# Value pages behind the key tiles: four in a row in place of one behind every second contraction step

## The chip, the cores and the metric

The kernel runs on all 8 cores of one Trainium2 chip, one program per core and no traffic between them. What counts is the device time of one execution on the slowest core, in microseconds (us); the median of several executions is given. A core has TensorE (matrix products), VectorE, ScalarE, GpSimd and SyncE; the profile calls them PE, DVE, ACT, POOL and SP, and PEld is the loading of weights into PE.

## The reference, cut to what matters

One inference step of a two-layer decoder: a pooling mixer, then attention with forgetting, for a prompt of 1024 tokens and for 8 samples of 4 new tokens each. Each sample also attends to 4096 past positions, kept in a cache of 128-row pages. The part that this case touches is the attention of the sample to its past, with P = 4096:

```python
def fox_sample(h, ck_pool, cv_pool, cl_pool, page_table, w_in, b_f, w_out):
    q, k, v, z, logf = fox_project(h, w_in, b_f)
    kp = ck_pool[page_table].reshape(B, P, N_HEADS, HEAD_DIM).astype(k.dtype)
    vp = cv_pool[page_table].reshape(B, P, N_HEADS, HEAD_DIM).astype(v.dtype)
    ...
    k_all = jnp.concatenate([kp, k], axis=1)
    v_all = jnp.concatenate([vp, v], axis=1)
    ...
    o = fox_attend(q, c_new, qpos, k_all, c_all, kpos, v_all)   # softmax(scores) @ v_all
    y = (o * jax.nn.silu(z)).astype(h.dtype) @ w_out
    return y, k, v, logf
```

A core holds one sample and 128 rows of the prompt. For its sample it multiplies 32 value pages of 128 x 1024 numbers (512 KB each) by the softmax weights, and sums the products.

## The kernel before

Every engine runs a program written out by hand, and the order of the work is the order in which these programs are written. Three stages matter here.

**Key tiles.** `key_tile(key, n, f)`, for f = 0 to 7, computes 128 channels of the prompt's keys. It has 8 contraction steps; a step is `row_step`, nine matmuls at L794 (the weights split in a high and a low part `w_hi`, `w_lo`, the rows `hl` too, three blocks of 344 or 340 columns). When a tile is through, VectorE moves it to `k_all` (L1551). The weights of tile f + 2 are loaded by SP when tile f is through, since two buffers take turns; ScalarE makes `w_hi` (L638) and POOL `w_lo` (L547) of them.

**Value pages.** `sample_page(p)` (L929) multiplies page p: four matmuls of 128 x 256 values by 16 columns of weights each, put on four separate groups of 32 columns of the array (`tile_position=(0, 32 * j)`), and all pages add up in one PSUM bank. The key tiles' and the prompt's matmuls use the whole array, or halves. In the tiles f = 2 to 7 one page follows every odd step k, four to a tile, 24 in all (`PAGES_FROM` = 2, `PAGES_A_TILE` = 4, `TILE_PAGES` = 24). In tile f = 2 some transposes of the softmax weights (`sample_turn`) stand at the steps 1, 3 and 5 also.

**Heads.** Then come the prompt's heads in a loop over f = 0 to 8: scores (L1023, L1030, L1031) of two heads, transposes (L1066), and the products with the values (L1082). `pages_beside(f)` gives the pages that stand in iteration f, two each from page `TILE_PAGES` on (`PAGES_A_HEAD` = 2): 24 and 25 in f = 0, and so on to 30 and 31 in f = 3. `LAST_PAGES`, the last iteration with pages (3), sets where the sample's last steps stand: `sample_last` in the iteration behind it, a transpose of the sample's output one further.

**How pages come.** POOL runs `page_rows(p)` (L618), an indirect DMA of the page into one of 8 buffers `v_pg`. `PAGE_SLOT` names the buffer; in the order listings below buffer 0 is v_pg_171, up to buffer 7, v_pg_178. A page whose buffer was used before waits on `pe_pv`, until PE has multiplied the page before it in that buffer. Buffers 5, 6 and 7 lie on rows `hl` that the last key tile reads, so their first pages wait for that tile. At the same moment SP issues what waited for the same tile: a chunk of the output weights, the prompt's values and keys (`out_v`, `out_k`), then four more chunks of weights. POOL's program issues pages 0 to 4, and for each f from 2 on forms `w_lo` of key tile f + 1 and then issues pages 5 + 4(f - 2) to 8 + 4(f - 2); behind the loop stand the rest, and the low parts of the output weights.

Of the kernel before, what the change touches and what calls it, by code (L numbers as in the profile page):

```python
# [28 lines left out]
KT = DM // P  # L29
# [13 lines left out]
PAGES_FROM, PAGES_A_TILE, PAGES_A_HEAD = 2, 4, 2  # L43
# [120 lines left out]
def page_slots():  # L164


    slot = [p % 5 for p in range(20)] + [0, 1, 4, 0, 1, 4, 5, 6, 7, 0, 1, 5]
    seen, turn, before = {}, [], []
    for p, at in enumerate(slot):
        earlier = seen.setdefault(at, [])  # L170
        turn.append(len(earlier))
        before.append(earlier[-1] if earlier else None)
        earlier.append(p)
    return slot, turn, before


PAGE_SLOT, PAGE_TURN, PAGE_BEFORE = page_slots()
LOW_PAGES = 1 + max(p for p in range(PAGES) if PAGE_SLOT[p] in (2, 3))
TILE_PAGES = (KT - PAGES_FROM) * PAGES_A_TILE


def chunk_width(c):
# [33 lines left out]
def build(nc, x_t, state_t, weights, small_w, b_forget, consts, pad, cache_k, cache_v, cache_logf, pages, pages_gu,  # L216
# [3 lines left out]
    with ExitStack() as ctx:  # L220
# [207 lines left out]
        def wait_done(eng, key):  # L428

            eng.wait_ge(tile_done[TILE[key][0]], TILE[key][1] + 1)  # L430
# [19 lines left out]
        def pages_beside(f):  # L450

            first = TILE_PAGES + PAGES_A_HEAD * f
            return range(min(first, PAGES), min(first + PAGES_A_HEAD, PAGES))

        LAST_PAGES = (PAGES - TILE_PAGES - 1) // PAGES_A_HEAD
        assert NEW_AT <= LAST_PAGES < KT - 2
# [9 lines left out]
        def turned_rows(o):  # L466

            return s_sb[:, 2 * o:2 * o + 2, :, :].rearrange("p u h k -> p (u h k)").rearrange("p (g c q) -> p g c q", g=4, q=NQ)
# [71 lines left out]
        def gpsimd_program(pool):  # L540
            def low(n):

                if n in VECTOR_LOWS:
                    return
                s, width = SLOT[n], chunk_width(CH[n])
                pool.wait_ge(act_wh, n + 1)
                nc.gpsimd.tensor_tensor(w_lo[s][:, 0:width], w_raw[s][:, 0:width], w_hi[s][:, 0:width].bitcast(F32),  # L547
                                        ALU.subtract).then_inc(pool_wl, 1)
# [56 lines left out]
            def page_rows(p):  # L605
                at = PAGE_SLOT[p]
                if PAGE_BEFORE[p] is not None:
                    pool.wait_ge(pe_pv, PAGE_BEFORE[p] + 1)
                elif at < 4:

                    wait_done(pool, ("v", 3, "t", 2))
                elif at == 4:

                    pool.wait_ge(pe_qk, QUADS)
                else:

                    wait_done(pool, ("k", 0, KT - 1))
                pool.indirect_dma_start(v_pg[at][:, :], None, v_rows,  # L618
                                        bass.IndirectOffsetOnAxis(ap=v_idx[:, p:p + 1], axis=0)).then_inc(v_full[at], 16)
# [4 lines left out]
            for f in range(PAGES_FROM, KT):  # L624
                if f + 1 < KT:
                    low(CH_AT["k", 0, f + 1])
                for p in range(PAGES_A_TILE):
                    page_rows(5 + PAGES_A_TILE * (f - PAGES_FROM) + p)
            for p in range(5 + TILE_PAGES, PAGES):
                page_rows(p)  # L630
            for n in range(CH_AT["w", 0, 0], len(CH)):
# [150 lines left out]
        def tensor_program(pe):  # L782
            def tile_start(key):
                half, n = TILE[key]
                if n:

                    pe.wait_ge(tile_free[half], n)
                return half
# [11 lines left out]
            def row_step(half, n, high, low, nk, k, at=0, step=P):  # L800

                c, s = slice(at + step * k, at + step * k + P), SLOT[n]
                return three([half_ps(half)[:, b, 0:width] for b, (_, width) in enumerate(BLOCKS)], w_hi[s][:, c], w_lo[s][:, c],
                             rows(high, k), rows(low, k), k == 0, k == nk - 1)
# [105 lines left out]
            def sample_turn(o):  # L910

                if o == 0:
                    pe.wait_ge(act_e, 2)
                else:
                    pe.wait_ge(act_st, o)
                for i in range(4):
                    mm = nc.tensor.transpose(aux[:, P * i:P * i + P], s_sb[:, 2 * o + i // 2, i % 2, :], ident)
                mm.then_inc(pe_st, 1)

            def sample_page(p):  # L920
                if p % TURN_PAGES == 0:
                    pe.wait_ge(act_st, p // TURN_PAGES + 1)
                if p == 0:

                    pe.wait_ge(dve_s, QUADS)
                pe.wait_ge(v_full[PAGE_SLOT[p]], 16 * (PAGE_TURN[p] + 1))
                for j in range(4):
                    c = 8 * (2 * (p // 4 % 2) + j // 2) + 4 * (j % 2)
                    mm = nc.tensor.matmul(b7[32 * j:32 * j + 16, 0:256],  # L929
                                          turned_rows(p // 8)[:, p % 4, c:c + 4, :].rearrange("p c q -> p (c q)"),  # L930
                                          v_pg[PAGE_SLOT[p]][:, 256 * j:256 * j + 256], start=p == 0, stop=p == PAGES - 1,
                                          tile_position=(0, 32 * j))
                mm.then_inc(pe_pv, 1)

            def key_tile(key, n, f):

                half = tile_start(key)
                for k in range(KT):
                    mm = row_step(half, n, h_hi, h_lo, KT, k)
                    if k == KT - 1:  # L940
                        mm.then_inc(tile_done[half], 1)
                    if f == PAGES_FROM and k in (1, 3, 5):
                        sample_turn((k + 1) // 2)
                    if f >= PAGES_FROM and k % 2:
                        sample_page(PAGES_A_TILE * (f - PAGES_FROM) + k // 2)
                if f == PAGES_FROM - 1:
                    sample_turn(0)

            pe.wait_ge(dve_cst, 1)
            for n, c in enumerate(CH):  # L950
# [5 lines left out]
                if c == ("u", 0, 0):  # L956

                    first, second = tile_start(c), tile_start(("u", 0, 1))
# [737 lines left out]
        with nc.Block() as block:  # L1696

            @block.sync
            def _(sp):
                sync_program(sp)  # L1700

            @block.gpsimd
            def _(pool):
                gpsimd_program(pool)

            @block.scalar
            def _(act):
                scalar_program(act)

            @block.tensor  # L1710
            def _(pe):
                tensor_program(pe)

            @block.vector
            def _(dve):
                vector_program(dve)
# [85 lines left out]
```

## Time and profile before

| | |
|---|---|
| time, median of 3 runs (lowest to highest) | 1081.39 us (1080.92 to 1081.43) |
| the profiled execution: its time, its span on the slowest core (core 1) | 1083.24 us, 1081.4 us |
| spans of the 8 cores in it | 1071.8 to 1081.4 us |
| PE busy, share of the span | 1019.6 us, 94% |
| DVE, ACT, POOL busy | 52%, 19%, 31% |
| DMA, mean over the span | 86 GB/s |
| chain of work that ended last, share of PE | 81% |

A span runs from the first to the last instruction of a core. The chain that ended last is followed back from the last instruction, at each step to what released it. All times within the run are counted in us from the start of the core's span. In the timeline a row is a run of like instructions: start, duration, engine, line, operation, output and inputs; matmuls overlap, so the time that a run takes is read from its start to the start of the next row, and not from its duration. "x8" on a row of L929 is one page: each of its four matmuls is recorded twice.

### The profile page before, as it was taken

How to read it: one execution, taken by the hardware profiler on the slowest of the kernel's cores; microseconds unless marked ns; L12 is line 12 of the kernel's file. 1: busy time of each engine (PE TensorE's matmuls, PEld its weight loads, DVE VectorE, ACT ScalarE, POOL GpSimd, SP SyncE). 2: the span in 40 equal slices, each digit the busy share in tenths (PEclk: the TensorE clock that was granted, in tenths of full speed). 3: DMA queues.
4: the chain of work that ended last, by engine and by line, in shares of the span. 5: the costliest groups of instructions: out<-in, count | busy, mean ns of one | idle time of the engine just before them, and what ended most of it. 6: DMA issues, size and time to landing. Idle time of an engine off the chain costs nothing.

```text
span 1081.4 us, 16222 instructions; the slowest of 8 cores (1071.8 to 1081.4 us)
## 1 busy us (share of the span) xinstructions
PE 1019.6 (94%) x7258; PEld 964.0 (89%) x7258; DVE 566.2 (52%) x794; ACT 204.4 (19%) x258; POOL 331.6 (31%) x185
## 2 busy tenths in 40 slices
PE   5989999999999999999999999987899999999987
PEld 4889999999999999999999999887799998885556
DVE  5896335482326583336693337456566530014675
ACT  5301101102110102111001117134100011003542
POOL 6611213212213213122113126345355514422221
PEclk9999999999999999999999999697999999999999
DMA  8002111112121012121011122064176633558210
GB/s 256 30 30 68 40 41 58 50 30 69 31 59 59 30 31 67 30 75 43 30 49 49 30 71 69 1 193 159 51 248 225 226 111 125 188 173 224 71 40 21
DMA packets 29023, 93.29 MB, mean 86 GB/s; under 512 B 3413, under 2 KB 5749, under 8 KB 28794
## 3 DMA queue, kind: packets, MB, share of 16 engines
q1 hardware_dynamic: 19194, 58.22, 17.4%
q0 software_dynamic: 9328, 33.84, 10.1%
q8 instruction: 57, 0.93, 0.4%
q10 hardware_dynamic: 432, 0.19, 0.1%
q14 instruction: 12, 0.10, 0.0%
HBM read 90.04 MB, written 2.20 MB: 85 GB/s over the span
## 4 chain that ended last, share of the span: by engine, by line
PE 81%; DVE 12%; issue 1%; DMA 1%; ACT 1%; DVEq 0%
PE ps L794 61%; PE ps L870 3%; PE ps L871 3%; PE ps L872 3%; PE ps L823 3%; PE ps L1023 2%; DVE hl L1190 2%; PE ps L929 2%; PE ps L906 2%; DVE pp_nm L1586 1%; PE ps L1066 1%; PE ps L1031 1%; DVE x L1298 1%; DMA w_raw<-in_weights 1%; DVE t L1260 1%
## 5 line engine op out<-in xcount | busy, mean ns | idle before, releaser
L547 POOL TENSOR_TENSOR w_lo<-w_raw,w_hi 128x1024 fp32r<-128x1024 f32 (+2 forms) x98 | 223.0, 2284 | 602.2 <-ACT w_hi L638 602.0
L794 PE MATMUL ps<-hl,w_hi 128*128 128x344 f32 (+1 forms) x1920 | 359.8, 323 | 18.9 <-DVE hl L1190 13.4
L794 PEld LDWEIGHTS ps<-hl,w_hi 128*128 128x128 f32 x1920 | 311.9, 189 | 31.1 <-issue 28.0
L794 PE MATMUL ps<-hl,w_lo 128*128 128x344 f32 (+1 forms) x960 | 204.0, 320 | 0.4 <-issue 0.4
L638 ACT CAST w_hi<-w_raw 128x1024 fp32r<-128x1024 f32 (+2 forms) x105 | 101.6, 974 | 467.4 <-DMA w_raw<-in_weights 467.3
L794 PEld LDWEIGHTS ps<-hl,w_lo 128*128 128x128 f32 x960 | 161.3, 188 | 0.8 <-issue 0.8
L1298 DVE TENSOR_TENSOR x<-x,ps 128x1032 f32<-128x1032 f32 x64 | 78.6, 1229 | 71.8 <-PE ps L794 71.4
L870 PE MATMUL ps<-w_hi,hl 128*128 128x256 f32 (+1 forms) x288 | 85.6, 297 | 5.0 <-DVE hl L1190 4.6
L871 PE MATMUL ps<-w_lo,hl 128*128 128x256 f32 (+1 forms) x288 | 84.1, 292 | 0.0
L872 PE MATMUL ps<-w_hi,hl 128*128 128x256 f32 (+1 forms) x288 | 83.9, 291 | 0.0
L794 PE MATMUL ps<-y_hi,w_hi 128*128 128x344 f32 (+1 forms) x384 | 81.2, 320 | 2.5 <-DVE t L1285 1.6
L794 PE MATMUL ps<-y_lo,w_hi 128*128 128x344 f32 (+1 forms) x384 | 81.1, 320 | 0.0
L794 PE MATMUL ps<-y_hi,w_lo 128*128 128x344 f32 (+1 forms) x384 | 81.0, 319 | 0.0
L1279 DVE TENSOR_TENSOR t<-ps,r_bc 128x1032 f32<-128x1032 f32 x16 | 19.7, 1232 | 93.7 <-PE ps L794 93.7
L794 PEld LDWEIGHTS ps<-y_hi,w_hi 128*128 128x128 f32 x384 | 63.7, 188 | 3.3 <-issue 1.8
L794 PEld LDWEIGHTS ps<-y_hi,w_lo 128*128 128x128 f32 x384 | 64.1, 188 | 0.0
L794 PEld LDWEIGHTS ps<-y_lo,w_hi 128*128 128x128 f32 x384 | 63.9, 188 | 0.0
L870 PEld LDWEIGHTS ps<-w_hi,hl 128*128 128x128 f32 x288 | 56.7, 197 | 7.6 <-issue 4.7
L679 ACT ACTIVATE t<-t 128x1032 f32<-128x1032 f32 x16 | 17.1, 1068 | 240.4 <-DVE t L1279 240.4
L872 PEld LDWEIGHTS ps<-w_hi,hl 128*128 128x128 f32 x288 | 56.9, 198 | 0.0
L871 PEld LDWEIGHTS ps<-w_lo,hl 128*128 128x128 f32 x288 | 56.8, 197 | 0.0
L1285 DVE SCALAR_TENSOR_TENSOR t<-ps,par,t 128x1032 f32<-128x1032 f32 x16 | 20.7, 1293 | 68.4 <-PE ps L794 68.4
(222 smaller groups left out, 1277.9 us busy)
## 6 DMA issues: line engine op xcount, KB each, us to landing
w_raw<-in_weights SPq DMA_DIRECT2D x86, 512.0 KB, 6.0
x<-in_x_t SPq DMA_DIRECT2D x8, 516.0 KB, 13.9
w_raw<-in_weights SPq DMA_DIRECT2D x16, 256.0 KB
s_sb<-decay SPq DMA_DIRECT2D x1, 1024.0 KB, 8.9
w_raw<-in_weights SPq DMA_DIRECT2D x2, 408.0 KB
out_k<-k_all SPq DMA_DIRECT2D x1, 528.0 KB, 20.6
out_y<-out_g SPq DMA_DIRECT2D x2, 264.0 KB, 2.2
k_raw<-in_cache_k,k_idx POOLq DMA_INDIRECT x32
```

The costliest lines, as they stand in the source:

```text
L547: nc.gpsimd.tensor_tensor(w_lo[s][:, 0:width], w_raw[s][:, 0:width], w_hi[s][:, 0:width].bitcast(F32), ALU.subtract).then_inc(pool_wl, 1)
L638: nc.scalar.copy(w_hi[s][:, 0:width], w_raw[s][:, 0:width]).then_inc(act_wh, 1)
L794: mm = nc.tensor.matmul(out, w, a[b], start=first and i == 0, stop=last and i == 2)
L823: mm = nc.tensor.matmul(ps[:, 3 * half, 0:2 * OWN].rearrange("p (h t) -> p h t", h=2), w[:, c], both(k), start=k == 0 and w is w_hi[s], st ...
L870: nc.tensor.matmul(out, high, w_hi[s][:, c], start=k == 0, stop=False)
L871: nc.tensor.matmul(out, high, w_lo[s][:, c], start=False, stop=False)
L872: mm = nc.tensor.matmul(out, low, w_hi[s][:, c], start=False, stop=k == KT - 1)
L906: mm = nc.tensor.matmul(b7[32 * cg:32 * cg + 32, PAGE * hh:PAGE * hh + PAGE], q_bd[:, i, :], kt[:, i, :], start=j == 0, stop=j == 3, tile_ ...
L929: mm = nc.tensor.matmul(b7[32 * j:32 * j + 16, 0:256], turned_rows(p // 8)[:, p % 4, c:c + 4, :].rearrange("p c q -> p (c q)"), v_pg[PAGE_ ...
L1023: nc.tensor.matmul(ps[:, score_bank(r) + b, :], q_t[rows, f, 0:P], k_all[rows, f, 512 * b:512 * b + 512], start=True, stop=False, tile_pos ...
L1190: V.scalar_tensor_tensor(h_lo[:, k, :], x[:, k, :], par[:, W_G + KT * n + k:W_G + KT * n + k + 1], h_hi[:, k, :].bitcast(F32), ALU.mult, A ...
L1298: freed(V.tensor_tensor(row, row, half_ps(TILE[key][0]), ALU.add), key)
```

## The change

In `key_tile` the page behind every odd step is gone. Behind the whole tile stand the pages that the new `pages_behind(f)` names: four for f = 2 to 6, three for f = 7. `TILE_PAGES` falls from 24 to 23, so page 23 moves to the heads, every pair there begins with an odd page, and page 31 stands alone in iteration 4; `LAST_PAGES` becomes 4. Pages 22 to 31 get other buffers. POOL's loop follows `pages_behind`.

```diff
-    slot = [p % 5 for p in range(20)] + [0, 1, 4, 0, 1, 4, 5, 6, 7, 0, 1, 5]
+    slot = [p % 5 for p in range(20)] + [0, 1, 4, 5, 6, 7, 0, 1, 5, 6, 7, 0]
...
-TILE_PAGES = (KT - PAGES_FROM) * PAGES_A_TILE
+TILE_PAGES = (KT - PAGES_FROM) * PAGES_A_TILE - 1
+
+
+def pages_behind(f):
+
+    first = PAGES_A_TILE * (f - PAGES_FROM)
+    return range(max(first, 0), min(first + PAGES_A_TILE, TILE_PAGES))
...
-                for p in range(PAGES_A_TILE):
-                    page_rows(5 + PAGES_A_TILE * (f - PAGES_FROM) + p)
+                for p in pages_behind(f):
+                    page_rows(5 + p)
...
                     if f == PAGES_FROM and k in (1, 3, 5):
                         sample_turn((k + 1) // 2)
-                    if f >= PAGES_FROM and k % 2:
-                        sample_page(PAGES_A_TILE * (f - PAGES_FROM) + k // 2)
+                for p in pages_behind(f):
+                    sample_page(p)
```

The new lines move what stands behind them by 6: L929 becomes L935, L794 becomes L800, L618 becomes L624.

**PE, in key tile f = 3.** Before, the end of step 5, page 6 behind it, and the start of step 6:

```order
L794 MATMUL ps<-hl,w_hi_93 128x344 x2
L794 MATMUL ps<-hl,w_hi_93 128x340
L794 MATMUL ps<-hl,w_lo_101 128x344 x2
L794 MATMUL ps<-hl,w_lo_101 128x340
L929 MATMUL ps<-v_pg_172,s_sb 16x256 x4
L794 MATMUL ps<-hl,w_hi_93 128x344 x2
```

After, the last step of the same tile, its four pages, and the first step of tile 4:

```order
L800 MATMUL ps<-hl,w_lo_101 128x344 x2
L800 MATMUL ps<-hl,w_lo_101 128x340
L935 MATMUL ps<-v_pg_175,s_sb 16x256 x4
L935 MATMUL ps<-v_pg_171,s_sb 16x256 x4
L935 MATMUL ps<-v_pg_172,s_sb 16x256 x4
L935 MATMUL ps<-v_pg_173,s_sb 16x256 x4
L800 MATMUL ps<-hl,w_hi_96 128x344 x2
```

The pages 4 to 7 stood one by one between steps, and stand in one row now.

**POOL, the last page loads.** Before (pages 21 to 31; `tile_done0` is the end of the last key tile, `pe_pv` a page multiplied):

```order
L618 DMA v_pg_172<-in_cache_v,v_idx 128x1024 [waits pe_pv]
L618 DMA v_pg_175<-in_cache_v,v_idx 128x1024 [waits pe_pv]
L618 DMA v_pg_171<-in_cache_v,v_idx 128x1024 [waits pe_pv]
L618 DMA v_pg_172<-in_cache_v,v_idx 128x1024 [waits pe_pv]
L618 DMA v_pg_175<-in_cache_v,v_idx 128x1024 [waits pe_pv]
L618 DMA v_pg_176<-in_cache_v,v_idx 128x1024 [waits tile_done0]
L618 DMA v_pg_177<-in_cache_v,v_idx 128x1024 [waits tile_done0]
L618 DMA v_pg_178<-in_cache_v,v_idx 128x1024 [waits tile_done0]
L618 DMA v_pg_171<-in_cache_v,v_idx 128x1024 [waits pe_pv]
L618 DMA v_pg_172<-in_cache_v,v_idx 128x1024 [waits pe_pv]
L618 DMA v_pg_176<-in_cache_v,v_idx 128x1024 [waits pe_pv]
```

After (pages 21 to 31):

```order
L624 DMA v_pg_172<-in_cache_v,v_idx 128x1024 [waits pe_pv]
L624 DMA v_pg_175<-in_cache_v,v_idx 128x1024 [waits pe_pv]
L624 DMA v_pg_176<-in_cache_v,v_idx 128x1024 [waits tile_done0]
L624 DMA v_pg_177<-in_cache_v,v_idx 128x1024 [waits tile_done0]
L624 DMA v_pg_178<-in_cache_v,v_idx 128x1024 [waits tile_done0]
L624 DMA v_pg_171<-in_cache_v,v_idx 128x1024 [waits pe_pv]
L624 DMA v_pg_172<-in_cache_v,v_idx 128x1024 [waits pe_pv]
L624 DMA v_pg_176<-in_cache_v,v_idx 128x1024 [waits pe_pv]
L624 DMA v_pg_177<-in_cache_v,v_idx 128x1024 [waits pe_pv]
L624 DMA v_pg_178<-in_cache_v,v_idx 128x1024 [waits pe_pv]
L624 DMA v_pg_171<-in_cache_v,v_idx 128x1024 [waits pe_pv]
```

The three loads that wait for the last key tile are those of pages 26, 27 and 28 before, and of pages 23, 24 and 25 now.

**PE, first iteration of the heads.** Before, from the last page of the key tiles to the pages 24 and 25 (more scores stand where rows are left out):

```order
L929 MATMUL ps<-v_pg_171,s_sb 16x256 x4
L1023 MATMUL ps<-k_all,q_t 128x512
L1031 MATMUL ps<-ckq,st_all 128x512
...
L1090 MATMUL ps<-k_all,q_n 32x4 x8
L929 MATMUL ps<-v_pg_172,s_sb 16x256 x4
L929 MATMUL ps<-v_pg_175,s_sb 16x256 x4
```

After, from the pages 20 to 22 to the pages 23 and 24:

```order
L935 MATMUL ps<-v_pg_171,s_sb 16x256 x4
L935 MATMUL ps<-v_pg_172,s_sb 16x256 x4
L935 MATMUL ps<-v_pg_175,s_sb 16x256 x4
L1029 MATMUL ps<-k_all,q_t 128x512
L1037 MATMUL ps<-ckq,st_all 128x512
...
L1096 MATMUL ps<-k_all,q_n 32x4 x8
L935 MATMUL ps<-v_pg_176,s_sb 16x256 x4
L935 MATMUL ps<-v_pg_177,s_sb 16x256 x4
```

The pair of the first iteration now reads the buffers 5 and 6.

## Rows read from the trace of the kernel before

**Rows 1.** The page: busy time of each engine over the span.

```profile
PE 1019.6 (94%) x7258; PEld 964.0 (89%) x7258; DVE 566.2 (52%) x794; ACT 204.4 (19%) x258; POOL 331.6 (31%) x185
```

**Rows 2.** Cores: span and mean granted clock of three of them.

```profile
core 1: 1081.4 us, clock 0.980
core 2: 1080.4 us, clock 0.979
core 3: 1079.4 us, clock 0.982
```

**Rows 3.** Timeline of core 1, PE: key tile 1, two steps without pages.

```profile
885.65 1.11 PE L794 MATMUL ps<-hl,w_hi 128*128 128x344 f32 x6
...
888.49 1.12 PE L794 MATMUL ps<-hl,w_hi 128*128 128x344 f32 x6
```

**Rows 4.** Timeline of core 1, PE: key tiles 2 and 3, two steps between two pages.

```profile
906.76 0.63 PE L929 MATMUL ps<-v_pg,s_sb 128*16 128x256 f32 x8
907.31 1.21 PE L794 MATMUL ps<-hl,w_hi 128*128 128x344 f32 x6
...
910.35 0.62 PE L929 MATMUL ps<-v_pg,s_sb 128*16 128x256 f32 x8
```

**Rows 5.** Timeline of core 1, DVE: where it takes key tiles 2 and 7.

```profile
906.87 1.24 DVE L1551 TENSOR_TENSOR k_all<-ps,r_bc 128x1032 f32<-128x1032 f32 x1 [14.09 <-PE ps L794]
...
978.40 1.23 DVE L1551 TENSOR_TENSOR k_all<-ps,r_bc 128x1032 f32<-128x1032 f32 x1 [10.88 <-PE ps L794]
```

**Rows 6.** Timeline of core 1, PE: the pair of pages in head iteration 1.

```profile
992.75 1.06 PE L929 MATMUL ps<-v_pg,s_sb 128*16 128x256 f32 x16
993.74 1.10 PE L1066 MATMUL ps<-con,p_p 128*128 128x128 f32 x8
```

**Rows 7.** Tile v_pg, core 4, window 930:945: a burst of four loads, issue and landing.

```profile
L618 POOL DMA_INDIRECT v_pg<-in_cache_v,v_idx x4: 936/938/952, 937.6 to 941.5; - x4
DMA to landing us min/median/max: 4.3/7.3/8.4
```

**Rows 8.** Timeline of core 1, POOL: the loads of pages 25, 26 and 27.

```profile
975.65 0.94 POOL L618 DMA_INDIRECT v_pg<-in_cache_v,v_idx  x1 [2.64 <-PE ps L929]
978.63 0.94 POOL L618 DMA_INDIRECT v_pg<-in_cache_v,v_idx  x1 [2.05 <-PE ps L794]
979.84 0.94 POOL L618 DMA_INDIRECT v_pg<-in_cache_v,v_idx  x1 [0.27 <-issue]
```

**Rows 9.** Tile v_pg, core 1, window 979.5:980: landing of page 27.

```profile
DMA to landing us min/median/max: 12.0/12.0/12.0
```

**Rows 10.** Tile v_pg, core 3, window 977.6:977.9: the same load there.

```profile
L618 POOL DMA_INDIRECT v_pg<-in_cache_v,v_idx x1: 937/937/937, 977.7 to 977.7; - x1
...
DMA to landing us min/median/max: 10.0/10.0/10.0
```

**Rows 11.** Timeline of core 3, PE: the pair of pages in head iteration 0.

```profile
982.85 1.04 PE L929 MATMUL ps<-v_pg,s_sb 128*16 128x256 f32 x16
```

**Rows 12.** Timeline of core 1, PE: page 23, then the pair 24 and 25.

```profile
978.29 0.62 PE L929 MATMUL ps<-v_pg,s_sb 128*16 128x256 f32 x8
...
984.95 1.04 PE L929 MATMUL ps<-v_pg,s_sb 128*16 128x256 f32 x16
```

**Rows 13.** Timeline of core 1, SP: its DMAs behind the last key tile.

```profile
978.39 0.33 SPq L490 DMA_DIRECT2D w_raw<-in_weights  x1
...
980.34 11.77 SPq L490 DMA_DIRECT2D w_raw<-in_weights  x4
```

**Rows 14.** Windows, core 1: length, busy us of five engines, granted clock, DMA share, GB/s.

```profile
982.00:997.00 15.00, 14.67 (x117) 7.11 (x117) 9.92 (x24) 5.73 (x14) 2.81 (x3) 1.00 1.02 273
```

**Rows 15.** The same view around an idle TensorE further ahead in the run.

```profile
744.40:748.00 3.60, 0.24 (x2) 0.03 (x1) 3.53 (x4) 0.00 (x0) 2.95 (x1) 0.99 1.01 372
748.00:749.90 1.90, 0.01 (x1) 0.04 (x1) 1.76 (x7) 0.12 (x1) 0.00 (x0) 0.50 0.78 285
749.90:754.80 4.90, 4.90 (x22) 4.90 (x23) 1.58 (x7) 2.28 (x4) 2.37 (x1) 0.50 0.06 16
754.80:757.00 2.20, 2.20 (x20) 2.20 (x19) 1.79 (x4) 1.26 (x2) 0.85 (x1) 1.00 0.64 229
```

## The prediction

> **What bounds the kernel now.** I read the page's engine shares first: PE is busy 94% of the span, no other engine above 52% [rows 1]. So time on PE counts, and on the slowest core, core 1 with 1081.4 us [rows 2]. Then the timeline of PE in the key tiles: two contraction steps and one page repeat without a hole. From the end of tile 2 to that of tile 7 pass 978.40 - 906.87 = 71.53 us, 14.31 us a tile [rows 5], while DVE only waits for PE there. The reader is to see that starts follow each other, so whatever one page costs on PE is paid in full. Last the loads: POOL's timeline, when a page's buffer is free, when it is issued, when it lands, against when PE wants it.
>
> **What a page costs.** Two steps without a page take 888.49 - 885.65 = 2.84 us [rows 3], two steps with one page 910.35 - 906.76 = 3.59 us [rows 4]; by tiles it is (14.31 - 4 x 2.84) / 4 = 0.74 us a page, which I take. The page's own run is 907.31 - 906.76 = 0.55 us [rows 4], so about 0.19 us more lie in the neighbours, before and behind the page, where PE goes from the whole array to four column groups and back. Two pages in a row take 993.74 - 992.75 = 0.99 us [rows 6], so the second adds 0.99 - 0.55 = 0.43 us (0.44 by the rounded rows). A group of n pages costs 0.31 + 0.43 n us: 0.31 once a group, wherever it stands.
>
> **Grouping.** Before there are 24 single pages in the tiles and 4 pairs in the heads, 28 groups. After there are 6 groups in the tiles and 5 in the heads (23 and 24, up to 29 and 30, and 31 alone), 11 groups. The number of pages is the same, so 17 groups x 0.31 = 5.3 us go from PE. Page 31 alone in iteration 4 is in this sum, as a group of its own. A lower end: if only the page's own fill went (0.55 - 0.43 = 0.12 us a group) and the neighbours kept their 0.19, it would be 17 x 0.12 = 2.0 us. I take 5.3, since the steps of rows 3 show what steps cost with nothing between them. I know of no reason for more than 5.3 here.
>
> **Loads in the key tiles.** They are bunched now: the first pages of a group are issued when the group before is multiplied, POOL's issues 1.21 us apart [rows 8]. The first page of each group has been loaded ahead; the next three are issued some 0.7, 1.9 and 3.1 us after the start of the group before. The last of them is wanted one tile later: 8 x 1.42 + 0.31 + 4 x 0.43 = 13.4 us, and 3 x 0.43 = 1.3 us more for the pages ahead of it. Bursts of four there landed in 4.3 to 8.4 us [rows 7], so it is there at 3.1 + 8.4 = 11.5 us against 14.7 us. No wait. The weights of the next tile but one are issued at the same moment, by SP, ahead of the pages, and have a whole tile to arrive; `w_lo` on POOL stands behind four page issues (4.8 us) as before. DVE's wait for 19 multiplied pages in iteration 6 now ends behind the tile's end, one tile before its result is wanted. These cost nothing.
>
> **Loads at the heads.** Here is the loss. The pair of iteration 0 was 24 and 25, in buffers that multiplied pages had freed; page 25 was issued at 975.65 [rows 8], 9.3 us ahead of the pair at 984.95 [rows 12]. Now the pair is 23 and 24, in buffers 5 and 6, which are free only when tile 7 is through. Page 23 takes the place in POOL's queue and in time of today's page 26 (issued at 978.63), page 24 that of today's page 27 (979.84) [rows 8]. Today's page 27 landed 12.0 us later, at 991.8 [rows 9], since SP issues its own transfers from 978.39 on, the last four of them held up for 11.77 us [rows 13], and the 16 DMA engines are full from 982 to 997 [rows 14]. Counted from the end of tile 7, PE would want page 24 at: today's start of the pair, 984.95, plus two pages more behind tile 7 (0.86), plus page 23 (0.43) = 986.2. The stall is 991.8 - 986.2 = 5.6 us on core 1. On core 3 the same load was issued at 977.7 and landed after 10.0, at 987.7 [rows 10]; wanted at 982.85 + 1.29 = 984.1 [rows 11], a stall of 3.6 us. I take 5.0 on core 1: the burst is the same, but page 25 was still on its way as it began, and is not now. Behind page 24 the third load of the burst is wanted only an iteration later, some 7 us after the stall, when it has long landed. DVE and ACT run ahead during the stall, but what they wait for next comes from PE, so nothing is won back.
>
> **The clock.** PE stands nearly idle for some 5 us there, with page 23 somewhere between. Further ahead in the run PE was idle from 744.4 to 749.9; the granted clock fell to 0.50 (of the two levels 1.2 and 2.4 GHz, the lower) at 748.0 and stayed there until 754.8, 4.90 us into the work. Those 4.90 us held 22 matmuls where at full clock 2.20 us held 20 [rows 15]: 2.5 us lost. The ends are nothing (no fall) and 2.5 x 6.8 / 4.9 = 3.5 us, if all 6.8 us of such a low stretch fall on work; I take 1.8, between them and below the 2.5 of that row, since page 23 breaks the idle time here.
>
> **Sum.** -5.3 + 5.0 + 1.8 = +1.5 us on core 1. The profiled execution took 1083.24 us with a span of 1081.4, 1.8 us around it; the median is 1081.39, about as long as that span. So the median goes to 1081.39 + 1.5 = 1082.9 us, and the span of a profiled execution to about 1082.9 too. Core 2 stands 1.0 us below core 1, core 3 2.0 [rows 2], and get the same grouping, so core 1 stays the slowest or changes with core 2 for less than 1 us.
>
> **The rivals.**
> (a) No stall: the pages land as in the key tiles. There the first two of a burst needed about 4.3 to 7.3 us [rows 7]; page 23 would land at 983 to 986 and page 24 at 984 to 987, just when wanted. What speaks against it is the 12.0 of rows 9 in this very place. It gives 1081.4 - 5.3 = 1076.1. The Trainium skill, page "DMA: Bandwidth & Descriptors", section "Anatomy of one DMA — SWDGE (gpsimd) path", fits such a DMA by 2.0 us plus the bytes over 436 GB/s; by that, as an estimate, a 512 KB page takes 3.2 us, both pages are in time, and the change is worth its whole gain. By that rule the time is that of (a); rows 9 and 14 show the queue full instead, and I trust them.
> (b) A shorter stall, as core 3's 3.6 to 5.0 us, and no fall of the clock: -5.3 + 3.6 = -1.7 to -0.3, so 1079.7 to 1081.1. For it speaks that page 23 cuts the idle time in two.
> (c) Slower: the fall comes in full. Place: the scores of iteration 1. Price: stall 5.6 and clock 3.5, less 5.3, is +3.8, so 1085.2; with the 2.0 of the lower end for the grouping in place of 5.3 it would be 1088.5. It decides from the point where stall and clock together pass 7.5 us (5.3 and the 2.2 of a measurable loss). That the slowest of eight cores counts, each with its own landing, speaks for it.
> (d) The grouping buys only the fills (2.0), stall 3.6 and no fall of the clock: +1.6, inside the forecast.
>
> **How the numbers follow.** The forecast 0.36, (a) 0.13, (b) 0.20, (c) 0.26, (d) 0.05. What a measurement of this kernel can tell from no change is about 0.2%, 2.2 us: faster is below 1079.2, slower above 1083.6. Faster: (a) and a part of (b), 0.20. Slower: (c) and the upper part of the forecast, 0.36. Within: 0.44. The range 1077.8 to 1085.7 leaves out most of (a) and the far end of (c), together 0.2. Both signs hold much of the chance; the forecast's own range is 1081.5 to 1084.
>
> **What would show it.** In the changed kernel: DVE takes key tiles 13.4 us apart in place of 14.3 (else the grouping is mis-sized, or pages are waited for in the tiles); a run of four pages of 1.84 us; PE idle before page 23 or 24 behind the first scores, released by the page's DMA, 3.6 to 5.6 us; the landing of that burst's second load at 10 to 12 us; granted clock 0.50 behind it. If PE has no hole there the loads were not as late as today's 26 and 27, and the time is near 1076. If it has a hole in the tiles, or a second one in iteration 1, the time is above 1085.

## The result and the profile after

The changed kernel takes 1088.47 us (median of 6 runs, 1086.72 to 1095.13) against 1081.41 us for the kernel before beside it; the ratio on record is 1.0055, interval [1.0033, 1.0077] (the medians alone would give 1.0065). It is slower by about half a per cent. The prediction said 1082.9 us and 1085.7 us at most. A second measurement, on another chip, gave 1.007 [1.0043, 1.0097]. Some executions, whatever the kernel, show some cores at a lower granted clock (0.81 in the profiled ones) for long stretches and are some per cent longer; the ratios leave those out, and in the profiled one of g3, which is of that kind, these stretches ended over 60 us before the heads.

The profiled execution took 1087.64 us. Its head line, the busy times that answer to [rows 1], and below them the spans of two cores ([rows 2]; the slowest is core 6 now):

```profile
span 1085.8 us, 16222 instructions; the slowest of 8 cores (1073.1 to 1085.8 us)
PE 1020.7 (94%) x7258; PEld 967.7 (89%) x7258; DVE 566.6 (52%) x794; ACT 204.4 (19%) x258; POOL 330.1 (30%) x185
```

```profile
core 1: 1081.1 us, clock 0.975
...
core 6: 1085.8 us, clock 0.974
```

The page hides the change: PE's busy time grew by 1 us, and the slowest core is another one. So I cut each core's span at three marks of PE's timeline: the first transposes of the softmax weights, at the end of key tile 1, the first scores, and the first output product (`y_own`). On core 6 these are 887.20, 968.85 and 1062.61.

| us | up to the key tiles with pages | these tiles | heads | output |
|---|---|---|---|---|
| before, all cores | 881.6 to 891.4 | 87.50 | 79.3 | 23.2 to 23.5 |
| after, core 1 | 887.6 | 81.65 | 88.59 | 23.3 |
| after, core 6 | 887.2 | 81.65 | 93.76 | 23.2 |
| after, the other six | 880.8 to 887.4 | 81.65 | 87.4 to 93.3 | 23.2 to 23.6 |

The first column isn't touched by the change; it differs by some us between cores and between executions of one kernel. The tiles gained 5.85 us on every core, the heads lost 8 to 14.5.

**The tiles gained.** DVE's timeline on core 6, where it takes key tiles 2 and 7, answers to [rows 5]: 67.04 us for five tiles, 13.41 a tile in place of 14.31. PE's timeline there, with a run of four pages, 942.47 - 940.62 = 1.85 us, and no step that waits:

```profile
900.50 1.23 DVE L1557 TENSOR_TENSOR k_all<-ps,r_bc 128x1032 f32<-128x1032 f32 x1 [11.87 <-PE ps L800]
...
967.54 1.23 DVE L1557 TENSOR_TENSOR k_all<-ps,r_bc 128x1032 f32<-128x1032 f32 x1 [9.67 <-PE ps L800]
```

```profile
940.62 1.92 PE L935 MATMUL ps<-v_pg,s_sb 128*16 128x256 f32 x32
942.47 1.22 PE L800 MATMUL ps<-hl,w_hi 128*128 128x344 f32 x6
```

**The heads lost it.** The same timeline of PE at the pages 23 and 24. Before the first page PE stood for 4.43 us, before the second for 0.53 more, both released by a page's DMA. The scores of iteration 0 start 1.51 us apart (970.33, 971.84); those of iteration 1, the same work, 2.73 us apart (982.12, 984.85):

```profile
970.33 1.12 PE L1029 MATMUL ps<-k_all,q_t 64*128 64x512 f32 x2
...
971.84 1.12 PE L1029 MATMUL ps<-k_all,q_t 64*128 64x512 f32 x2
...
979.56 1.05 PE L935 MATMUL ps<-v_pg,s_sb 128*16 128x256 f32 x8 [4.43 <-DMA v_pg<-in_cache_v,v_idx]
981.14 1.05 PE L935 MATMUL ps<-v_pg,s_sb 128*16 128x256 f32 x8 [0.53 <-DMA v_pg<-in_cache_v,v_idx]
982.12 2.07 PE L1029 MATMUL ps<-k_all,q_t 64*128 64x512 f32 x2
...
984.85 2.07 PE L1029 MATMUL ps<-k_all,q_t 64*128 64x512 f32 x2
```

Windows of core 6 (length, busy us of PE, PEld, DVE, ACT, POOL, granted clock, DMA share, GB/s), to be read beside [rows 15]: the clock is 0.50 from 978.0 to 998.4, and between 982 and 994 PE is busy in every microsecond of it:

```profile
973.60:978.00 4.40, 1.53 (x20) 0.44 (x19) 1.42 (x3) 1.21 (x2) 0.09 (x1) 0.99 1.08 261
978.00:982.00 4.00, 1.92 (x16) 0.32 (x16) 3.72 (x13) 1.52 (x5) 0.94 (x1) 0.50 0.99 265
982.00:986.00 4.00, 4.00 (x9) 1.28 (x5) 0.97 (x4) 0.45 (x4) 0.94 (x1) 0.50 0.98 260
986.00:990.00 4.00, 4.00 (x13) 2.45 (x12) 0.58 (x1) 0.59 (x1) 0.00 (x0) 0.50 0.97 283
990.00:994.00 4.00, 4.00 (x5) 0.79 (x3) 1.24 (x2) 0.00 (x0) 0.00 (x0) 0.50 0.99 290
994.00:998.40 4.40, 4.40 (x27) 2.38 (x26) 0.00 (x0) 0.61 (x2) 1.88 (x2) 0.50 0.67 213
998.40:1004.00 5.60, 4.76 (x47) 3.21 (x46) 4.36 (x8) 4.02 (x7) 1.32 (x1) 1.00 0.46 176
```

The first of the two loads was issued at 967.77, and landed 11.7 us later; this is the last line of the view by tile for that load, and it answers to [rows 9]. The second took 12.0.

```profile
DMA to landing us min/median/max: 11.7/11.7/11.7
```

Core by core, the heads are the 79.31 us of before, plus 0.74 for page 31, plus the waits for the pages 23 and 24, plus a rest that I read as the price of the clock:

| core | heads | waits | rest over 80.05 + waits | clock at 0.50 for |
|---|---|---|---|---|
| 0, 1, 2 | 87.41, 88.59, 88.37 | 2.80, 4.18, 3.89 | 4.6, 4.4, 4.4 | 10.2 us |
| 3, 4, 5 | 90.38, 89.68, 90.52 | 5.61, 4.91, 5.36 | 4.7, 4.7, 5.1 | 13.7 us |
| 6, 7 | 93.76, 93.33 | 4.96, 4.87 | 8.8, 8.4 | 20.5 us |

A part of a low stretch lies in the wait, where it costs nothing: on cores 3, 4 and 5 the clock had fallen earlier in the wait, so the longer stretch cost hardly more than on cores 0 to 2. The reading of the rest can be checked: within the low stretch PE was busy for 8.6 to 10.3 us on the cores 0 to 5, and for 18.3 and 17.6 us on 6 and 7. The rest is 0.48 to 0.50 of that busy time on every core, which is what work at half the clock loses.

### The profile page after: what moved, and what is told of

It reads as the page before. It is cut to its first block, busy times and chain, and to the rows that moved or that the text cites. A ratio compares the mean times of both kernels' runs of the same rounds, so it can differ in the third digit from the quotient of the medians.

```text
span 1085.8 us, 16222 instructions; the slowest of 8 cores (1073.1 to 1085.8 us)
## 1 busy us (share of the span) xinstructions
PE 1020.7 (94%) x7258; PEld 967.7 (89%) x7258; DVE 566.6 (52%) x794; ACT 204.4 (19%) x258; POOL 330.1 (30%) x185
## 4 chain that ended last, share of the span: by engine, by line
PE 82%; DVE 10%; DMA 2%; issue 1%; ACT 1%; POOL 0%; DVEq 0%
PE ps L800 62%; PE ps L876 3%; PE ps L877 3%; PE ps L878 3%; PE ps L829 3%; PE ps L1029 2%; DVE hl L1196 2%; PE ps L912 2%; PE ps L935 1%; PE ps L1072 1%; DMA v_pg<-in_cache_v,v_idx 1%; DVE pp_nm L1592 1%; DVE x L1304 1%; PE ps L1037 1%; DMA w_raw<-in_weights 1%
## 5 line engine op out<-in xcount | busy, mean ns | idle before, releaser
L800 PE MATMUL ps<-hl,w_hi 128*128 128x344 f32 (+1 forms) x1920 | 360.9, 324 | 18.7 <-DVE hl L1196 13.1
L800 PEld LDWEIGHTS ps<-hl,w_hi 128*128 128x128 f32 x1920 | 315.7, 191 | 22.6 <-issue 21.3
L800 PE MATMUL ps<-hl,w_lo 128*128 128x344 f32 (+1 forms) x960 | 205.6, 323 | 0.6 <-issue 0.6
L800 PEld LDWEIGHTS ps<-hl,w_lo 128*128 128x128 f32 x960 | 162.9, 190 | 0.7 <-issue 0.5
L800 PE MATMUL ps<-y_hi,w_hi 128*128 128x344 f32 (+1 forms) x384 | 81.3, 320 | 2.9 <-DVE t L1291 1.6
L878 PE MATMUL ps<-w_hi,hl 128*128 128x256 f32 (+1 forms) x288 | 83.1, 289 | 0.0
L800 PE MATMUL ps<-y_lo,w_hi 128*128 128x344 f32 (+1 forms) x384 | 81.1, 320 | 0.0
L800 PE MATMUL ps<-y_hi,w_lo 128*128 128x344 f32 (+1 forms) x384 | 81.0, 319 | 0.0
L1285 DVE TENSOR_TENSOR t<-ps,r_bc 128x1032 f32<-128x1032 f32 x16 | 19.7, 1233 | 93.7 <-PE ps L800 93.6
L800 PEld LDWEIGHTS ps<-y_hi,w_hi 128*128 128x128 f32 x384 | 63.6, 188 | 3.9 <-DVE x L1304 2.1
L800 PEld LDWEIGHTS ps<-y_hi,w_lo 128*128 128x128 f32 x384 | 64.1, 188 | 0.0
L800 PEld LDWEIGHTS ps<-y_lo,w_hi 128*128 128x128 f32 x384 | 63.9, 188 | 0.0
L624 POOL DMA_INDIRECT v_pg<-in_cache_v,v_idx x32 | 31.3, 979 | 81.2 <-PE ps L935 49.9
```

Of the source, the lines that this page charges most:

```text
L624: pool.indirect_dma_start(v_pg[at][:, :], None, v_rows, bass.IndirectOffsetOnAxis(ap=v_idx[:, p:p + 1], axis=0)).then_inc(v_full[at], 16)
L800: mm = nc.tensor.matmul(out, w, a[b], start=first and i == 0, stop=last and i == 2)
L878: mm = nc.tensor.matmul(out, low, w_hi[s][:, c], start=False, stop=k == KT - 1)
```

## The experiments

The theory: the pages 23 and 24 land late only because SP puts 1.5 MB and more into the DMA queues at the same moment, and the idle time behind that drops the clock. Rivals: the bunched pages cost something by themselves; the loss is the full DMA queues slowing the heads; the clock doesn't depend on PE's idle time. Stage figures are of profiled executions, the ratios of the timed runs against the kernel before on the same chip. The front of a core differs from execution to execution, so stages tell these kernels apart more sharply than the ratios do.

**e1_pair_later.** The first pair one iteration later, everything else as changed.

```diff
-            first = TILE_PAGES + PAGES_A_HEAD * f
-            return range(min(first, PAGES), min(first + PAGES_A_HEAD, PAGES))
+            first = TILE_PAGES + PAGES_A_HEAD * (f - 1)
+            return range(min(first, PAGES), min(first + PAGES_A_HEAD, PAGES)) if f else range(0)
-        LAST_PAGES = (PAGES - TILE_PAGES - 1) // PAGES_A_HEAD
+        LAST_PAGES = (PAGES - TILE_PAGES - 1) // PAGES_A_HEAD + 1
```

> The changed kernel, but the heads' iteration 0 has no pages: the pairs 23/24 to 29/30 stand in iterations 1 to 4 and page 31 in 5. Theory 'wait and clock' (all that was lost hangs on the wait for pages 23 and 24, and on the half clock that follows it): they are wanted some 7 to 8 us later than in the changed kernel and have landed, so no wait, no low clock behind the last key tile, and the 5.3 us of the grouping remain: 1076 us. Theory 'bunched loads' (four loads at once, or the grouping itself, cost time somewhere else, or set off the low clock): it stays at or above 1081 us although PE waits for no page.

Measured: ratio 0.9991 [0.997, 1.0011]. Tiles 81.65 on all cores, heads 81.5 to 83.1 us, a wait for a page on one core only (1.2 us), and no low clock directly behind the tiles. The forecast of 1076 us was missed: by its time alone, 1082.1 us, this run fits the rival of the bunched loads. The stages tell the two apart. The tiles keep their whole gain, and the wait of 2.8 to 5.6 us with the long low stretch behind it is gone, so that part of the loss goes with the early pair. But the heads are 1.4 to 3.1 us above 80.05, by a new gap of 1.98 us that is taken up below. On four cores (0, 1, 2, 5) the clock was at 0.50 for 3.4 us behind that gap, and their heads are the long ones, 83.1 us.

**e2_single_late_pair.** The other half alone: the changed kernel's buffers and its pair 23 and 24 in iteration 0, the pages 0 to 22 singly behind odd steps again.

```diff
-                for p in pages_behind(f):
-                    sample_page(p)
+                    if k % 2 and PAGES_A_TILE * (f - PAGES_FROM) + k // 2 in pages_behind(f):
+                        sample_page(PAGES_A_TILE * (f - PAGES_FROM) + k // 2)
```

> The changed kernel's buffers, 23 pages in the tiles and 23/24 in iteration 0 of the heads, but the pages in the tiles stand one by one again behind the odd steps (none behind the last one). Theory 'wait and clock': the grouping's 5.3 us are gone, the wait of 4 to 6 us and the low clock stay: 1088.5 + 5 = 1092 to 1095 us, granted clock 0.50 for 10 to 20 us behind the wait. Theory 'bunched loads': with the loads spread as before it is back near 1081 to 1084 us.

Measured: ratio 1.0126 [1.0105, 1.0147]. Tiles 86.95, heads 88.7 to 94.4. On core 0, PE's timeline:

```profile
984.61 1.12 PE L1029 MATMUL ps<-k_all,q_t 64*128 64x512 f32 x2
...
989.79 1.05 PE L935 MATMUL ps<-v_pg,s_sb 128*16 128x256 f32 x8 [3.37 <-DMA v_pg<-in_cache_v,v_idx]
993.00 1.05 PE L935 MATMUL ps<-v_pg,s_sb 128*16 128x256 f32 x8 [2.16 <-DMA v_pg<-in_cache_v,v_idx]
993.98 2.07 PE L1029 MATMUL ps<-k_all,q_t 64*128 64x512 f32 x2
```

Heads 94.22 = 80.05 + 5.53 of waits + 8.6. The wait and the slow matmuls come with the pair and its buffers, without any grouping. 86.95 - 81.65 = 5.30 us is then what the grouping gives in the tiles for the same 23 pages: 17 fewer groups at 0.31. The low stretches were 10.2 to 20.5 us long on seven cores and 23.9 us on core 3.

**e3_fill.** The changed kernel, with five more matmuls that nobody reads, in front of the pair.

```diff
+                    for _ in range(FILL):
+                        nc.tensor.matmul(turn_b, ident, k_all[:, 0, 0:512], start=True, stop=True)
```

> The changed kernel with five extra matmuls (128 x 512, full array, into a free bank, their result unused) behind the first scores, some 4.3 us of work where PE waits for pages 23 and 24. They do nothing for the output. Theory 'clock' (the idle time drops the clock, and that costs more than the wait): the time until page 24 is the same, the clock stays at 1.00 and 3 to 8 us come back: 1081 to 1083 us. Rival 'wait only' (the low level comes with the transfers or with the kind of work in the heads, not with the idle time): still 1087 to 1089 us and a clock of 0.50.

Measured: ratio 1.0032 [1.0005, 1.0059], with 4.5 us of added work on PE, whose result is thrown away. By the ratios some 2.5 us came back, where 3 to 8 were expected; two cores kept a low stretch. Core 4, PE's timeline, and a window of it:

```profile
967.88 4.56 PE L1131 MATMUL ps<-k_all,con 128*128 128x512 f32 x10
972.37 1.06 PE L936 MATMUL ps<-v_pg,s_sb 128*16 128x256 f32 x16
973.36 1.12 PE L1030 MATMUL ps<-k_all,q_t 64*128 64x512 f32 x2
```

```profile
960.00:975.00 15.00, 15.00 (x87) 5.65 (x86) 7.31 (x19) 3.17 (x9) 6.09 (x7) 1.00 0.87 272
```

The queue is as full as before, but PE isn't idle, and the clock stays at 1.00. The heads here are 84.67 = 80.05 + 4.49 of fill + 0.1. Six of eight cores kept the full clock (with 0 to 2.0 us of waiting left); core 0 still waited 1.84 and was at 0.50 for 6.8 us, core 3 waited 1.04 and was at 0.50 for 13.7 us. With 4.5 us of useless work on PE the heads were 84.6 to 86.9 us long on those six, against 87.4 to 93.8 with the wait in its place.

**e4_sp_holds.** The changed kernel; SP issues what waited for the last key tile only when the pages 23 and 24 are in.

```diff
+                if c == ("w", 0, 1):
+                    wait_done(sp, ("k", 0, KT - 1))
+                    for p in (TILE_PAGES, TILE_PAGES + 1):
+                        sp.wait_ge(v_full[PAGE_SLOT[p]], 16 * (PAGE_TURN[p] + 1))
```

> The changed kernel, but SP issues what waits for the last key tile (weights, out_v, out_k) only when pages 23 and 24 have landed. Theory 'crowded queue' (these two loads need 10 to 12 us because SP's transfers run beside them): they land 4.5 to 6 us after issue, PE waits under 1 us, no low clock, 1076 to 1077 us. Rival 'slow by themselves' (a burst of five indirect loads, or the other cores' traffic, makes them slow): landing stays above 9 us and the time at 1087 to 1089 us.

Measured: ratio 0.9967 [0.9942, 0.9993]. Tiles 81.65, heads 80.04 to 80.07 on seven cores and 80.71 on core 1, which waited 0.46 us. Core 4: the landing of page 23's load, issued at 961.35 (view by tile), the pair in PE's timeline, and SP's transfers, that start at 967.73, 6 us later than they could:

```profile
DMA to landing us min/median/max: 4.5/4.5/4.5
```

```profile
968.40 0.31 PE L1100 MATMUL ps<-k_all,q_n 128*32 128x4 f32 x16
968.55 1.04 PE L939 MATMUL ps<-v_pg,s_sb 128*16 128x256 f32 x16
969.52 1.12 PE L1033 MATMUL ps<-k_all,q_t 64*128 64x512 f32 x2
```

```profile
967.73 0.33 SPq L500 DMA_DIRECT2D w_raw<-in_weights  x1
...
969.67 6.75 SPq L500 DMA_DIRECT2D w_raw<-in_weights  x4
```

Page 24 landed after 5.0 us. On the four cores whose trace has the landings, the two pages needed 4.5 to 6.1 us; in the changed kernel 9.1 to 12.7. Core 1, the one that waited, had page 24 about 7 us after its issue. Without SP's transfers beside them the loads need about half the time or less, and the heads are the 79.31 + 0.74 of the prediction's own terms. The full queue has no price of its own either: it only moved, to 968.5 to 985, where the DMA share is 1.01, and PE runs through it. The hold acts on all eight cores at once, so it doesn't tell whether a core's own SP transfers make its pages late or those of all the cores together.

**f1_after_again** is the changed kernel once more, beside the next three.

> The changed kernel once more, beside the next three on one chip. Both theories expect about +0.5% against the kernel before (1.0033 to 1.0077 earlier). By stage, each core: key tiles 81.65 us, heads 87 to 94, PE waits of 2.8 to 5.6 us for the pages 23 and 24, granted clock 0.50 behind them. It is the yardstick for the others.

Measured: ratio 1.007 [1.0043, 1.0097]; tiles 81.65, heads 88.1 to 93.7, waits 3.3 to 5.1 us, the clock at 0.50 for 10.2 us on three cores and 20.5 us on five.

**f2_before_holds.** The kernel before with the hold alone.

```diff
+                if c == ("w", 0, 1):
+                    wait_done(sp, ("k", 0, KT - 1))
+                    for p in (TILE_PAGES + 2, TILE_PAGES + 3):
+                        sp.wait_ge(v_full[PAGE_SLOT[p]], 16 * (PAGE_TURN[p] + 1))
```

> The kernel before, with only the hold on SyncE: it issues what waits for the last key tile after that tile and after the pages 26 and 27 have landed. Theory A (the crowded queue costs only where PE wants a page out of it): nothing was waited for there before, so the time is that of before, ratio 0.999 to 1.001, stages 87.5 / 79.3 / 23.3 us. Theory B (the held transfers gain by themselves, through less contention or an earlier part of the output stage): faster than before by 2 us or more, and the gain of the changed kernel with the hold was not the grouping's.

Measured: ratio 0.9997 [0.9981, 1.0013]; 87.50, 79.3 and 23.3 us as before. The hold gains nothing by itself; theory A stands.

**f3_four_held.** The hold ahead of the last four chunks only.

```diff
-                if c == ("w", 0, 1):
+                if c == ("w", 0, 2):
```

> The changed kernel, with only the last four chunks of output weights (2 MB) held until the pages 23 and 24 have landed; one chunk, the value rows and the key rows (1.5 MB) still go at the end of the last key tile. Theory A (bytes ahead in the queue decide the landing): 1.5 + 1.0 MB at the 273 GB/s of the full queue is 9 us, so the second page lands after 7 to 9.5 us in place of 12, wait 0 to 3 us, heads 80 to 84 us, time 1076 to 1081 by the scale of 1081.4 for before. Theory B (the four chunks are held up themselves and take no share from the pages): landing and wait as in the changed kernel, heads 87 to 94, time 1087 to 1089.

Measured: ratio 1.007 [1.0044, 1.0097], heads 87.8 to 94.3: as the changed kernel. SP's timeline on core 0 (the four chunks wait until 978.98), and PE's:

```profile
965.94 0.33 SPq L500 DMA_DIRECT2D w_raw<-in_weights  x1
...
966.69 0.34 SPq L536 DMA_DIRECT2D out_v<-v_sb  x1
967.26 0.59 SPq L539 DMA_DIRECT2D out_k<-k_all  x1
978.98 2.35 SPq L500 DMA_DIRECT2D w_raw<-in_weights  x4
```

```profile
976.81 1.06 PE L939 MATMUL ps<-v_pg,s_sb 128*16 128x256 f32 x8 [3.26 <-DMA v_pg<-in_cache_v,v_idx]
978.97 1.05 PE L939 MATMUL ps<-v_pg,s_sb 128*16 128x256 f32 x8 [1.11 <-DMA v_pg<-in_cache_v,v_idx]
```

The two pages landed after 10.6 and 11.4 us, on the same core of f1, with nothing held, after 9.5 and 10.2. My estimate by bytes over bandwidth (7 to 9.5 us) fell: the four chunks take nothing from the pages. What is left is the 1.5 MB that SP issues within 1.5 us of the pages; that alone keeps them late. Which of its three large transfers does it wasn't tried. The Trainium skill, page "DMA: Bandwidth & Descriptors", section "Queues, rings and completion order", says that a DMA engine takes turns between the queues that have work, a packet at a time. The landings fit it in kind: 4.5 to 6.1 us alone, 9.1 to 12.7 beside another queue's work.

**f4_wait_clean.** The hold, and PE waits for page 27 too before the pair, as SP does. Only the page loads are in the queues during that wait.

```diff
-                    for p in (TILE_PAGES, TILE_PAGES + 1):
+                    for p in (TILE_PAGES, TILE_PAGES + 1, 27):
...
+                if f == 0:
+                    pe.wait_ge(v_full[PAGE_SLOT[27]], 16 * (PAGE_TURN[27] + 1))
                 for p in pages_beside(f):
```

> The changed kernel with the hold on SyncE, and PE made to wait, ahead of the pages 23 and 24, for page 27 too (and SyncE with it): one idle stretch of PE with no full queue behind it. From the landings of the kernel with the hold (4.5 to 8.2 us after an issue at about 966.3, PE there at 968.5) the wait is 2.3 to 6 us. Theory A (idle time of PE by itself brings the half clock): granted clock 0.50 for 7 to 20 us behind the wait on the cores that waited 3 us or more, heads 80.05 + wait + 3 to 9 us. Theory B (the low clock in the heads came with the full queue, or the waits split in two): at most one stretch of 3.4 us, heads 80.05 + wait + 0 to 2 us.

Measured: ratio 1.006 [1.004, 1.0079]. Waits of 3.4 and 3.9 us on cores 4 and 1 gave the clock 0.50 for 10.2 us and heads of 88.2 and 88.4; waits of 3.9 to 5.0 us on the other six gave 20.5 us and heads of 92.5 to 93.6. Over 80.05 and the wait this is 4.8 and 4.5, and 8.5 to 8.6. Windows of core 1, then of core 0:

```profile
971.00:976.10 5.10, 1.20 (x20) 0.43 (x18) 4.27 (x14) 2.36 (x9) 0.00 (x0) 0.91 0.73 270
976.10:985.20 9.10, 9.05 (x32) 3.75 (x32) 0.58 (x4) 0.69 (x3) 1.87 (x2) 0.50 0.80 161
985.20:988.00 2.80, 2.80 (x8) 1.04 (x7) 1.82 (x2) 0.00 (x0) 0.00 (x0) 0.97 1.05 251
```

```profile
967.20:971.10 3.90, 0.03 (x4) 0.00 (x0) 3.62 (x13) 1.84 (x7) 0.00 (x0) 0.79 0.60 244
971.10:989.90 18.80, 18.78 (x68) 7.92 (x70) 2.85 (x7) 1.99 (x5) 3.74 (x4) 0.50 0.94 222
989.90:993.00 3.10, 2.49 (x37) 2.25 (x34) 2.62 (x6) 2.08 (x5) 0.00 (x0) 0.99 0.94 244
```

PE is busy in 9.05 of the 9.1 and 18.78 of the 18.8 us at 0.50, and loses a little under half of them. The clock fell within the wait on every core (at 969.5 on core 0, at 975.1 on core 1), before SP started its transfers (971.23 and 976.25). So idle time of PE by itself, without SP's transfers beside it, brings the fall and has the price seen in the changed kernel: theory A. The full queue that follows the wait here doesn't do it, since in e4 PE ran through the same at 1.00. Why one core gets 10.2 us and another 20.5 after the same wait (3.94 and 3.89) stays open.

**g1_holds_again, g2_hold_one, g3_later_holds.** The kernel of e4 again; the same with SP held for page 23 alone; and e1 with the hold of e4. The edit of g2 against e4:

```diff
-                    for p in (TILE_PAGES, TILE_PAGES + 1):
+                    for p in (TILE_PAGES,):
```

> The changed kernel with the hold on SyncE (until the pages 23 and 24 have landed) once more, on another call. If its gain is the stage sum (-5.85 us in the key tiles, +0.74 for page 31 in the heads), the ratio to before lies near 0.9953 (0.993 to 0.998); if the first measurement's 0.9967 was luck, the interval reaches over 1.

> The same with the hold ended as soon as page 23 has landed, so that SyncE's 1.5 MB start up to 0.5 us before page 24 is in. Page 24 is mostly in the queue already: expected landing within 1 us of the full hold, PE waits of 0 to 0.5 us, heads 80.05 to 80.6, ratio as the full hold. If a transfer that starts last still delays the rest of a page (rival), page 24 is late by 2 us or more and heads are 82 to 85.

> The kernel whose first pair stands one iteration later (page pairs in the iterations 1 to 4, page 31 in 5), with the hold on SyncE added. Without the hold its heads took 81.5 to 83.1 us, with a 1.98 us gap of PE behind VectorE while GpSimd formed w_lo. If that gap came from the moment at which the weights landed, the hold moves GpSimd's w_lo and the heads fall to 80.05 to 80.6, ratio 0.995; if it comes from the order of the pages, heads stay at 81.5 to 83, ratio 0.997 to 0.999.

Measured: g1 0.9978 [0.9928, 1.0028], g2 0.9967 [0.9906, 1.0029], g3 1.0008 [0.995, 1.0065]. These three were measured together, and scatter too widely to tell any of them from before, so by what g1 expected its ratio leaves open whether e4's gain was luck. Two other figures don't. The mean span of the eight cores, over the executions that the ratios rest on, is 4.6 us below that of the kernel before in e4, and 3.7 us in g1. And the stages stand apart: g1 has tiles 81.65 and heads 80.06 to 80.33 on seven cores (81.33 on core 4), g2 81.65 and 80.05 to 80.42, with one wait of 0.17 us, so SP may start once page 23 is in. Against 87.50 and 79.31 that is 5.1 us less on nearly every core. The two ratios of the kernel of e4 and g1, weighted by their intervals, give 0.997 [0.995, 0.999].

g3's heads stay long, 81.4 to 81.5 us on the cores 0, 1 and 7 and 81.5 to 83.1 on the others, so the gap isn't a matter of when the weights land. Core 0 of g3, PE's timeline, then DVE's and POOL's:

```profile
992.00 1.09 PE L1076 MATMUL ps<-con,p_p 128*128 128x128 f32 x8 [1.96 <-DVE p_p L1603]
```

```profile
989.30 1.78 DVE L1616 TENSOR_TENSOR y_own<-z_t,y_own 128x128 fp32r<-128x128 f32 x1
...
991.19 0.75 DVE L1603 TENSOR_SCALAR p_p<-p_p,pp_r 128x1024 f32<-128x1024 f32 x1
...
992.05 2.65 DVE L1603 TENSOR_SCALAR p_p<-p_p,pp_r 128x1024 f32<-128x1024 f32 x1
```

```profile
987.61 0.94 POOL L628 DMA_INDIRECT v_pg<-in_cache_v,v_idx  x1 [0.30 <-issue]
988.57 2.35 POOL L557 TENSOR_TENSOR w_lo<-w_raw,w_hi 128x1024 fp32r<-128x1024 f32 x1
991.73 2.42 POOL L557 TENSOR_TENSOR w_lo<-w_raw,w_hi 128x1024 fp32r<-128x1024 f32 x1 [0.81 <-ACT w_hi L648]
```

And DVE on core 0 of g1 at the same two operations, with POOL idle:

```profile
990.94 0.28 DVE L1616 TENSOR_TENSOR y_own<-z_t,y_own 128x128 fp32r<-128x128 f32 x1
...
991.33 0.75 DVE L1603 TENSOR_SCALAR p_p<-p_p,pp_r 128x1024 f32<-128x1024 f32 x1
```

PE waits until 992.00 for the `p_p` that DVE starts at 991.19, and that one stands behind `y_own`, 1.5 us longer than in g1. With the pairs one iteration later, POOL's last page loads wait one iteration longer, its `w_lo` stands behind them, and runs beside DVE just where PE waits for DVE. I read the 1.4 us that the heads are longer on the cores without a fall of the clock as this, and the rest on the others as the low stretch of 3.4 us; no run moved `w_lo` alone.

## Why the prediction was wrong

It gave +1.5 us, 1082.9 us; the median moved by 7.1. Step by step:

- **Grouping, -5.3.** Right. Tiles -5.85 and page 31 +0.74 are -5.11 net; e2 against the changed kernel gives 17 groups at 0.31 directly. Rival (d)'s 2.0 is out.
- **Loads in the key tiles, nothing.** Right: 13.41 us a tile, and no wait in them.
- **Loads at the heads, +5.0 (3.6 to 5.6).** Right as a mechanism and in size: 4.18 us on core 1, 4.96 on core 6, seven of eight cores within the range (core 0 had 2.80). The landing of 12.0 read from today's page 27 was the landing of page 24. Rival (a), and the fit of the Trainium skill that gave the same (page "DMA: Bandwidth & Descriptors", section "Anatomy of one DMA — SWDGE (gpsimd) path"), describe the kernel with the hold: there the pages landed after 4.5 to 6.1 us on the cores whose trace has it, above the 3.2 of the fit, but in time on seven of the eight.
- **The clock, +1.8 (0 to 3.5).** This step failed. The fall was foreseen, and its size taken from a place where the clock came back 4.90 us into the work [rows 15]; the upper end was that same stretch of 6.8 us, all on work. Measured were stretches of 10.2 to 20.5 us, with 4.4 to 5.1 us lost on six cores and 8.4 to 8.8 on two. The discount for page 23 breaking the idle time had no ground either: on core 0 of f3 the wait came in two pieces, 3.26 and 1.11 us, and 93.21 us of heads are 8.8 us over 80.05 and these. I took one row's recovery for a property of the chip, and let the bound be its largest reading, where the row only showed one instance. The trace of the kernel before held longer ones, shown below the list.
- **The slowest core stays 1 or 2.** Wrong too. For core 1 the corrected sum is -5.11 + 4.18 + 4.36 = +3.43 us; for core 6 it is -5.11 + 4.96 + 8.75 = +8.60; the mean over the eight is +5.1 (+6.1 in f1). The 7.1 us of the median lie between, since the time is that of the slowest core. With two prices for the clock, 4 us apart, some core paid the higher one in each of the five profiled executions with these waits. Nor was core 1 the slowest by rule: over the 26 executions of the kernel before on which e1's ratio rests, it was the slowest in six, core 2 in seven, the cores 0, 3 and 6 in the rest.

Rival (c) had the place and the mechanism, and with its own clock term of 3.5 it still ended at 1085.2. The 1088.5 at its far end, equal to the measured median, is luck: it takes 2.0 for the grouping, where 5.1 was measured. The point from which (c) was to decide, stall and clock together above 7.5 us, was right: they were 8.3 to 13.7 on seven of the eight cores, and the time got slower. The signs named for a time above 1085 were a hole in the tiles or a second one in iteration 1; there is neither, and the clock alone took it there.

The longer stretches of the kernel before stand well ahead of the pages, where DVE forms the rows `hl` (L1190) and nothing is changed. Core 1, in the view of [rows 15] (the cores 3 and 6 have one of 20.5 us there too, four others one of 10.2):

```profile
676.30:696.80 20.50, 17.92 (x78) 16.95 (x78) 10.08 (x8) 0.38 (x2) 6.59 (x3) 0.50 0.00 1
```

The column of the granted clock reads 0.50 over the whole 20.5 us, and PE was busy for 17.92 of them. Half of that busy time, 9.0 us as an estimate of what was lost, is close to the 8.8 that core 6 lost behind its wait. Read over all cores, this trace could have given the clock term a range up to 9 us.

## What to carry to other kernels

A stall of TensorE such as these, of 3 to 6 us, is to be priced as the stall plus a stretch at half clock, and the length of that stretch must not be taken from one other place of the trace: look at every low stretch of every core, and take the range. Here they were 10 to 20 us, with PE busy in 8.6 to 18.3 of them, so a 5 us wait cost 10 to 14 in all. When a load is moved to a moment at which another queue starts its own transfers, hold the ones that nobody awaits until the awaited ones have landed; four lines turned +0.6% into -0.3%. With eight cores and a price that falls in steps, forecast the unluckiest core and not the one that was slowest in one execution before.

## What the runs showed of the hardware that was not expected

- The granted clock stayed at 0.50 for 10.2, 13.7 or 20.5 us behind waits of 2.8 to 5.6 us (23.9 us on core 3 of e2), though PE had no gap in most of it (windows of core 6 above: 4.00 us busy in each 4.00). Further ahead in the run of the kernel before it came back after 6.8 us on core 1 [rows 15], and at another place after 20.5.
- Waits of 1.0 to 1.8 us behind filler work dropped it on two cores (6.8 and 13.7 us at 0.50), waits of 1.2 and 2.0 us (the latter in two pieces) left it at 1.00 on two others.
- The first two page loads of the same burst landed in 4.5 to 6.1 us, or in 9.1 to 12.7, by whether 1.5 MB of another queue started with them on every core; 2 MB more behind it changed nothing.
- DVE's operations on SBUF alone stretch while POOL runs a product of two tensors: `y_own` 1.78 us in place of 0.28, `p_p` 2.65 in place of 0.75. The Trainium skill, page "GPSIMD Engine Reference", section "1. Specifications", names this sharing for DVE instructions with two SBUF inputs or in a two-port mode; `y_own`, with two SBUF inputs, agrees with its 1.78 us.
